# Decode attention over paged values: four batch halves side by side in TensorE's column groups, or one batch half at a time with a mask and a sum on VectorE

### Which function is being tuned?

```python
def diff_attention(q, k_parts, v_parts, q_pos, k_pos, lam, slopes):
    qf = q.astype(F32) * (HEAD_DIM ** -0.5)
    s = jnp.concatenate([jnp.einsum('bqhmd,bkhmd->bmhqk', qf, k.astype(F32)) for k in k_parts], axis=-1)
    dist = (q_pos[:, None] - k_pos[None, :]).astype(F32)
    bias = jnp.where(dist >= 0, -slopes[:, None, None] * dist, MASK_VALUE)
    p = jax.nn.softmax(s + bias, axis=-1)
    a = p[:, 0] - lam * p[:, 1]
...
    o = jnp.einsum('bhqk,bkhv->bqhv', a_parts[0], v_parts[0].astype(F32))
...
k_past = cache_k[page_table].reshape(dec_b, past_len, N_HEADS, 2, HEAD_DIM)
v_past = cache_v[page_table].reshape(dec_b, past_len, N_HEADS, V_DIM)
```

### What was edited?

Each decode step now handles one half of one batch element, with all four pages: four matmuls with 4 stationary columns that add up in the same four partitions of bank 5. VectorE then multiplies the 4x512 result by a mask made of the 4x4 identity, so that of row h only the 128 columns of head h stay, and sums over the four heads with a reduction whose innermost axis steps over 128 numbers; the 4x128 result (head by value column) goes to `dor`. TensorE waits for that (`dec_diag`) before the next step's decode matmuls. After the loop 16 transposes of 4x128 tiles fill bank 4, and ScalarE copies from there. The counts at which ring slots come free change accordingly.

```diff
-        dmk = hTflat[:, 1040:1040 + 512]
-        DOT = 256
+        dmk = hTflat[0:4, 1040:1040 + 512]
+        dor = take(hTflat, 1552, (2 * NB, P))[0:4]
...
             if VP0 <= b < AO0:
-                return dec_pv, (b - VP0) // 4 * 4 + (b - VP0) % 2 * 2 + 2
+                return dec_pv, (b - VP0) // 2 * 2 + 2
...
-            s.wait_ge(dec_dt, 4)
-            s.activation(doT, ps[:, 6, DOT:DOT + NB * NH], ACT.Copy).then_inc(dec_o, 1)
+            s.wait_ge(dec_dt, 1)
+            s.activation(doT, ps[:, 4, 0:NB * NH], ACT.Copy).then_inc(dec_o, 1)
...
-            def pick_heads(four):
-
-                pe.wait_ge(dec_diag, four + 1)
-                for h in range(4):
-                    at = 16 * (four % 2) + h
-                    own = ident[:, at:at + 109:36]
-                    ins = pe.matmul(ps[:, 6, DOT + 16 * four + h:DOT + 16 * four + h + 13:4],
-                                    dmk[:, h * P:(h + 1) * P], own, start=True, stop=True)
-                ins.then_inc(dec_dt, 1)
...
                 if k in DEC_STEPS:
-                    four, c = divmod(DEC_STEPS.index(k), PAGES)
+                    n = DEC_STEPS.index(k)
+                    b, half = divmod(n, 2)
                     pe.wait_ge(dec_aT, 1)
-                    if four >= 1:
-                        pe.wait_ge(dec_diag, four)
-                    for g in range(4):
-                        b, half = 2 * four + g // 2, g % 2
-                        slot_loaded(pe, VP0 + 2 * b + c // 2)
-                        ins = pe.matmul(ps[32 * g:32 * g + 32, 5, :], daT[:, c, four // 2 * 32:four // 2 * 32 + 32],
+                    if n >= 1:
+                        pe.wait_ge(dec_diag, n)
+                    slot_loaded(pe, VP0 + 2 * b)
+                    slot_loaded(pe, VP0 + 2 * b + 1)
+                    for c in range(PAGES):
+                        ins = pe.matmul(ps[0:4, 5, :], daT[:, c, 4 * n:4 * n + 4],
                                         ringslot(VP0 + 2 * b + c // 2, (2, D))[:, c % 2, half * 512:(half + 1) * 512],
                                         start=c == 0, stop=c == PAGES - 1)
                     ins.then_inc(dec_pv, 1)
-                    if four >= 1 and c == 0:
-                        pick_heads(four - 1)
-            pick_heads(3)
+            pe.wait_ge(dec_diag, 2 * NB)
+            for n in range(2 * NB):
+                ins = pe.transpose(ps[:, 4, 4 * n:4 * n + 4], dor[:, n, :], ident[0:4, 0:4])
+            ins.then_inc(dec_dt, 1)
...
-                if k - 1 in DEC_STEPS[PAGES - 1::PAGES]:
-                    four = DEC_STEPS.index(k - 1) // PAGES
-                    e.wait_ge(dec_pv, PAGES * (four + 1))
-                    if four >= 1:
-                        e.wait_ge(dec_dt, four)
-                    e.tensor_copy(dmk, ps[:, 5, :]).then_inc(dec_diag, 1)
+                if k - 1 in DEC_STEPS:
+                    n = DEC_STEPS.index(k - 1)
+                    e.wait_ge(dec_pv, n + 1)
+                    link(e, e.tensor_tensor(dmk.rearrange("p (h d) -> p h d", h=4),
+                                            ps[0:4, 5, :].rearrange("p (h d) -> p h d", h=4),
+                                            ident[0:4, 0:4].unsqueeze(2).broadcast_to([4, 4, P]), ALU.mult))
+                    e.tensor_reduce(dor[:, n, :], dmk.rearrange("p (h d) -> p d h", h=4), AX_X, ALU.add)\
+                        .then_inc(dec_diag, 1)
```

### Where does the old version spend its time?

One profiled execution on the slowest core, in us unless ns is written; L12 is line 12 of the kernel. 1 busy time (PEld: TensorE's weight loads), 2 busy tenths in 40 slices (PEclk: granted clock), 3 DMA queues, 4 the chain that ended last, 5 costly groups with the idle time before them and its releaser, 6 DMA issues. The chain is left out here.

```text
span 1505.8 us, 22249 instructions
## 1 busy us (share of the span) xinstructions
PE 1211.3 (80%) x8947; PEld 1087.0 (72%) x8947; DVE 546.1 (36%) x980; ACT 410.3 (27%) x861; POOL 168.6 (11%) x129
## 2 busy tenths in 40 slices
PE   1799999996899972888893499976988856888890
PEld 1799999996899962777772499973548745777760
DVE  2422223338622232111112534769754340111115
ACT  4423244442412140000001632224863410000001
POOL 0300000005100002000002004765000011000002
PEclk9899999999899965999997699985998857999995
DMA  7572222221232204788888126875390115888855
GB/s 239 208 295 84 84 85 85 84 87 38 68 104 85 97 16 183 263 323 321 316 311 277 47 85 211 280 243 200 115 333 29 57 42 204 329 331 317 324 199 198
DMA packets 113405, 270.85 MB, mean 180 GB/s; under 512 B 11094, under 2 KB 69742, under 8 KB 105134
## 3 DMA queue, kind: packets, MB, share of 16 engines
q1 hardware_dynamic: 92768, 230.77, 43.1%
q0 software_dynamic: 9424, 33.13, 5.8%
q10 hardware_dynamic: 11142, 5.96, 1.5%
HBM read 225.43 MB, written 44.40 MB: 179 GB/s over the span
## 5 line engine op out<-in xcount | busy, mean ns | idle before, releaser
L998 PE MATMUL ps<-hT_parts,wh 128*128 128x260 f32 x1152 | 327.0, 284 | 0.0
L1144 PE MATMUL ps<-U,ring 128*128 128x128 f32 x2048 | 242.0, 280 | 44.5 <-DVE U L1613 44.5
L1144 PEld LDWEIGHTS ps<-U,ring 128*128 128x128 f32 x2048 | 236.2, 195 | 52.1 <-issue 33.5
L1375 DVE TENSOR_TENSOR ring_parts<-ring,wh 128x1024 fp32r<-128x1024 f32 x104 | 138.2, 1331 | 264.6 <-ACT wh L710 264.6
L996 PE MATMUL ps<-x_parts,wh 128*128 128x260 f32 x768 | 219.8, 286 | 8.7 <-ACTq L749 7.9
L998 PEld LDWEIGHTS ps<-hT_parts,wh 128*128 128x128 f32 x1152 | 218.6, 190 | 0.0
L997 PE MATMUL ps<-x_parts,ring_parts 128*128 128x260 f32 x768 | 217.4, 283 | 0.0
L996 PE MATMUL ps<-V_parts,wh 128*128 128x260 f32 x512 | 148.0, 289 | 8.0 <-DVE U_parts L1491 4.8
L996 PEld LDWEIGHTS ps<-x_parts,wh 128*128 128x128 f32 x768 | 145.6, 190 | 9.2 <-ACTq L749 8.0
L997 PE MATMUL ps<-V_parts,ring_parts 128*128 128x260 f32 x512 | 146.4, 286 | 0.0
L997 PEld LDWEIGHTS ps<-x_parts,ring_parts 128*128 128x128 f32 x768 | 145.4, 189 | 0.0
(11 more groups left out here) (249 smaller groups left out, 1689.3 us busy)
## 6 DMA issues: line engine op xcount, KB each, us to landing
ring<-in_w_e_gate SPq DMA_DIRECT2D x32, 1024.0 KB, 4.9
ring<-in_w_e_up SPq DMA_DIRECT2D x32, 1024.0 KB, 7.7
ring<-in_w_e_down SPq DMA_DIRECT2D x32, 1024.0 KB, 8.6
ring<-in_w_uv SPq DMA_DIRECT2D x24, 1024.0 KB, 5.7
U<-slots_dram SPq DMA_DIRECT2D x32, 512.0 KB, 5.6
slots_dram<-U SPq DMA_DIRECT2D x32, 512.0 KB, 9.0
ring<-in_cache_k SPq DMA_DIRECT2D x32, 512.0 KB, 4.4
ring<-in_cache_v SPq DMA_DIRECT2D x32, 512.0 KB, 5.3
```

What stands on the lines that cost most here:

```text
L998: ins = pe.matmul(to, wh[:, chunk % 2, c, :], rhs_l(c, half), start=False, stop=last and c == DC - 1)
L1144: ins = pe.matmul(ps[:, 2 + q, f * SLOTS:(f + 1) * SLOTS], w[:, c, (f % 2) * P:(f % 2 + 1) * P], xsT[:, q, c, :], start=c == 0, stop=c == ...
L1375: e.tensor_tensor(low_parts(b, half), w, plain(wh[:, chunk % 2]), ALU.subtract).then_inc(split_lo, 1)
```

### How long did it take before?

| | us |
|---|---|
| median of 3 runs | 1509.33 |
| lowest and highest | 1507.61, 1510.69 |
| the profiled execution, its own time | 1507.61 |
| its span in the profile | 1505.8 |
| decode steps: first L1295 to last L1295 | 1072.37 to 1118.02 |

### What was expected?

The prediction took TensorE to bound layer 1's attention stretch. Its terms, 36.5 - 3.0 + 1.7 + 0.95 = +36.1 us on a profiled 1507.6, gave 1543.7 us, forecast as a 1545 us median, range 1538 to 1554.

### Did it help?

Change in run time: +2.6%.

The changed kernel takes 1548.2 us in the median of four runs (1546.9 to 1549.2), the kernel before 1509.5 us: a ratio of 1.0257, with a 95% interval of 1.024 to 1.0275. The forecast was 1545 us in a range of 1538 to 1554. The profiled execution took 1544.7 us, its span is 1542.9 us, 37.1 us above that of before.

What follows compares the result with a forecast made beforehand.

Steps and rivals of the forecast that it cites:

- What bounds the stretch: Layer 1's attention: TensorE sets the pace, so a microsecond added there lengthens the kernel unless another wait takes it.
- The decode matmuls: Decode blocks in one column group: 3.43 us a step, 2.43 more, or 36.5 us for the first 15 blocks.
- The upper bound of 0.17 us a block: Decode blocks: if the array drains after each, the last record's overhang adds 0.17 us a step, 2.7 in all.
- Three picks in the loop: TensorE's pick_heads: three of its four runs lie in the loop, 0.99 us each; removing them gives -3.0 us.
- What VectorE gets: Mask and sum each step, 0.68 us each, covered by TensorE; `dec_diag` wait costs about nothing more, with almost no margin.
- The last line of the prediction: Decode blocks: the prediction is wrong if a block is not near 3.4 us or TensorE waits for the reduction.
- The tail: From last block to last value product: the 16th block adds 1.7 us, not 2.43; bounds 0.25 and 2.43.
- The 16 transposes: After the loop: sixteen take 1.90 us where the last pick_heads took 0.95, so +0.95; bounds +0.7 and +1.3 us.
- matmuls wait for each other's sum: Rival for decode blocks: accumulating matmuls cost 0.59 us a record instead of 0.43, +20 us, 1565 us; chance 0.04.
- the charge by stationary columns: Rival for decode blocks: 4 stationary columns set the price, so not slower; about 1504 us at 0.86 a block; chance 0.03.
- The slower sum: Rival: VectorE's strided reduction bounds a step; 1558 us at the upper bound, forecast range 1550 to 1558; chance 0.13.
- The value pages: Costed at nothing: pages asked for at least 16 us ahead land within 9.7; a late one would stall TensorE 5.4 us.

Runs made afterwards that it cites:

- pages_apart: Changed kernel with each page's decode matmul in its own column group, the sum over pages left out; 1518.4 us, ratio 1.0065 to the kernel before.
- wide_stationary: Changed kernel with 128 stationary columns instead of 4 in each decode matmul, using other weight columns; 1547.6 us, ratio 1.0259 to the kernel before.
- sum_ladder: Changed kernel, reduction alternating four ways: SBUF neighbours 0.674 us, SBUF steps of 8 1.046, SBUF steps of 128 1.025, PSUM steps of 128 without mask 0.678.
- sum_from_psum: Changed kernel, complete, with the masked product written back to PSUM and summed there, still 128 apart; 1543.6 us, ratio 1.0234 to the kernel before.
- adjacent_sum: Changed kernel with the reduction adding four neighbouring numbers instead of four 128 apart; 1546.3 us, ratio 1.0252 to the kernel before.

### Why was the prediction right, and which of its terms were not?

**What bounds the stretch.** Right. TensorE set it before and after, busy 47.06 of 47.70 us and then 83.86 of 86.04, at a granted clock of 1.00 both times. From the first block to `doT`'s transpose are 53.72 us before (1072.37 to 1126.09) and 92.94 after (1071.69 to 1164.63), +39.2 us, against +37.1 for the spans and +38.7 for the medians. The stages outside took 2 us less in this execution.

**The decode matmuls, forecast +36.5 us for 15 blocks.** That sharing one column group makes the block long is shown by pages_apart (0.97 us in four groups, 3.53 in one), the indifference to narrow weights by wide_stationary (3.61 us with 128 stationary columns). The block is 3.53 us and not 3.43: 15 x 2.53 = 38.0 us. I had taken the price from L1162, whose successor loads its weights ahead; the decode block's does not. The upper bound of 0.17 us a block covered it, for another reason than I gave. Three picks in the loop: -3.0, as forecast.

**What VectorE gets, forecast no wait.** This step failed. The sum is 1.02 us instead of 0.68. VectorE has it at 3.60 + 0.04 + 0.68 + 0.04 + 1.02 = 5.4 us and TensorE starts the block at 5.47, 0.25 us above the 5.22 of block and old attention part (3.53 + 1.69), seven times: +1.75 us, and 0.1 in the other steps. The last line of the prediction had named such a wait as a sign of being wrong, and the sign came; the time still fell inside the range, as the wait was short. I had named it the weakest point and its rival with 0.13, but took the free stride from a row that reads PSUM, and out of PSUM the sum does take 0.68 us in steps of 128 (sum_ladder, sum_from_psum). The rival's own figure was mis-summed too: by the prediction's step lengths a sum of 1.0 us gives some 1548 us and not 1549, and either lies inside the 1539 to 1550 that the forecast itself claimed. 38.0 - 3.0 + 1.9 = +36.9 us is what the blocks show (82.52 - 45.65).

**The tail, forecast +1.7 us.** It is +2.06 (7.87 us from last block to last value product, against 5.81). The slower sum is 0.22 us of the difference: with the fast sum the same way takes 7.65 us, in adjacent_sum (1153.63 to 1161.28) and in sum_from_psum (1151.63 to 1159.28). In the changed kernel the chain that I described runs through the sum; with the fast one TensorE's last transposes follow at once on a value product, so the sum no longer ends the wait there.

**The 16 transposes, forecast +0.95 us.** This term was mis-sized. From the last value product to `doT`'s transpose went 2.26 us before and 2.55 after: +0.29. The eight transposes from which I took the price ran while the granted clock was 0.50, which the prediction left out of account (columns as in the earlier trace rows):

```profile
1215.00:1220.00 5.00, 5.00 (x28) 4.93 (x28) 0.30 (x4) 0.00 (x0) 0.00 (x0) 0.50 0.01 3
```

The sixteen run at 1.00 here and take 1.15 us. At half clock they take 1.86 us, as adjacent_sum shows.

**Rivals.** That matmuls wait for each other's sum falls (weights are loaded every 0.43 us within a block), and so does the charge by stationary columns (3.53 us with 4 of them, 3.61 with 128). The slower sum came as a part, 0.35 us, and its price in the loop was 1.9 us and not the 12. The value pages were ahead of need: TensorE has no wait for a transfer in the stretch; its waits there are 2.2 us before seven of the blocks and 0.3 us for ScalarE (L933). The block in one column group, 3.53 us, is 3.6 times the 0.97 us of pages_apart.

The terms add up to 36.9 + 2.06 + 0.29 = +39.2 us where I had +36.1. Those that came short (blocks +1.5, sum +1.9, tail +0.4) outweigh the transposes, which were too dear by 0.7. To that extent two errors met, and the closeness of the forecast is luck.

### What carries over to other kernels?

Look whether small matmuls run side by side in column groups before moving them into one: here four 128x512 matmuls held TensorE for 0.97 us in four groups and for 3.53 us in one, and the 3.53 us came with 4 stationary columns, 3.61 with 128. What a faster or slower helper engine costs is read against the shortest step in which it must answer, and with it the place of the wait: the same mask and sum was 4 to 5 us slower than the old code with the pick one block behind it, part of it in a stretch at a granted clock of 0.51 behind the waits, and 3 us faster with the pick three blocks behind. With the price of a row look up its memory, its successor and its clock. Here the sum in steps of 128 took 1.02 us out of SBUF and 0.68 out of PSUM, a block with 128 stationary columns took 3.51 us where the successor's weights were loaded ahead and 3.61 where not, and the sixteen transposes took 1.15 us at a granted clock of 1.00 and 1.86 at 0.50.

### What did the runs show of the hardware?

VectorE's sum of 512 numbers takes 0.67 us from neighbours in SBUF (adjacent_sum, sum_ladder), 1.03 us with steps of 128 numbers and 1.05 with steps of 8 (sum_ladder), and 0.68 us with steps of 128 out of PSUM (sum_ladder, sum_from_psum). A mask multiplied in place in PSUM costs 0.69 us (sum_from_psum), one to SBUF 0.68 (adjacent_sum). Four 128x512 matmuls in four column groups held TensorE for 0.97 us (pages_apart), in one column group for 3.53 (the changed kernel). In wide_stationary the next matmul's weights were loaded beneath the block's last record when they were of the same form (1158.43, its first record 1158.86), and only after it when they were of another (1086.77, first record 1086.78).
